# A hybrid SSD and RG-LRU layer on 8 cores: transposes of the chunk norms and the second norm by DMA in place of TensorE

## The diff under test

The transposes on TensorE, their PSUM buffers and ScalarE's copies go. The sync engine issues DMA transposes of 128x128 bf16 blocks from SBUF to SBUF instead: four for each of 32 chunks, eight for each of 16 tiles of the second norm. The chunk's tile gets a second buffer, taken from the scratch tile of ScalarE's squares; the squares are now written to the buffer that the norm will overwrite. The writer of a buffer waits until the DMA transposes of two chunks or tiles earlier have landed. The sync engine's list keeps its order, so the loads of `lv`, of the LRU's block weights and of `w_out` stand behind transposes.

```diff
-        gn_sb = carve(M_LW + 16 * KB, [128, 512], BF16)
-        junk_a = carve(M_LW + 17 * KB, [128, 512], BF16)
+        gn_sb = [carve(M_LW + 16 * KB + i * KB, [128, 512], BF16) for i in range(2)]
...
@@ sync engine
-            sp.wait_ge(s_ctr, 34)
-            sp.dma_start(out=lv, in_=lvec[:, :, :]).then_inc(s_lv, 16)
+            for q in range(1, 33):
+                g, c = (q - 1) // 16, (q - 1) % 16 + 1
+                if q == 18:
+                    sp.wait_ge(s_ctr, 34)
+                    sp.dma_start(out=lv, in_=lvec[:, :, :]).then_inc(s_lv, 16)
+                sp.wait_ge(s_gn, q)
+                for j in range(4):
+                    sp.dma_start(out=yT_ssd[:, g * 4 + j, (c - 1) * 128: c * 128], in_=gn_sb[q % 2][:, j * 128:(j + 1) * 128],
+                                 transpose=True).then_inc(s_yT[q % 2], 16)
...
+            for t in range(16):
+                sp.wait_ge(s_ub2, t + 1)
+                for kc in range(8):
+                    sp.dma_start(out=u2T[:, kc, t * 128:(t + 1) * 128], in_=ub2[t % 2][:, kc * 128:(kc + 1) * 128],
+                                 transpose=True).then_inc(s_u2T[t % 2], 16)
+
             sp.wait_ge(s_olmm, 32)
...
@@ TensorE: gn_transposes and n2_transposes with their calls are gone, and in y_diag
-                if c == 1 and g == 1:
-                    pe.wait_ge(s_yT, q - 1)
-                elif q >= 3:
-                    pe.wait_ge(s_yT, q - 2)
...
@@ TensorE, before the LRU's gates
-            pe.wait_ge(s_yT, 32)
+            for i in range(2):
+                pe.wait_ge(s_yT[i], 1024)
...
@@ TensorE, feed-forward part
                     if q == 0:
-                        pe.wait_ge(s_u2T, 4 * tg + 4)
+                        for i in range(2):
+                            pe.wait_ge(s_u2T[i], 128 * (2 * tg + 2))
...
@@ VectorE, chunk_norm
-                if q >= 2:
-                    dve.wait_ge(s_tp, q - 1)
-                dve.scalar_tensor_tensor(out=gn_sb, in0=t1_sb[c % 2], ...
+                dve.scalar_tensor_tensor(out=gn_sb[q % 2], in0=t1_sb[c % 2], ...
...
@@ VectorE, apply2
                 if t >= 2:
-                    dve.wait_ge(s_tp2, t - 1)
+                    dve.wait_ge(s_u2T[t % 2], 128 * (t // 2))
                 dve.scalar_tensor_tensor(out=ub2[t % 2], in0=h1[:, t, :], ...
...
@@ ScalarE, chunk_rstd (yt_copy and u2_copy with their calls are gone)
-                act.activation(out=junk_a, in_=t1_sb[c % 2], func=AF.Square, ...
+                if q >= 3:
+                    act.wait_ge(s_yT[q % 2], 64 * ((q - 1) // 2))
+                act.activation(out=gn_sb[q % 2], in_=t1_sb[c % 2], func=AF.Square, ...
```

More of the change, by code:

```diff
@@ L268, in build @@
         s_gn = sem("gn_ready")
-        s_tp = sem("gn_transposed")
-        s_yT = sem("yT_written")
+        s_yT = [sem("yT_written%d" % i) for i in range(2)]
         s_x1mm = sem("inproj_x1_mm")
@@ L319, in build @@
         s_ub2 = sem("norm2_ub")
-        s_tp2 = sem("norm2_transposed")
-        s_u2T = sem("u2T_written")
+        s_u2T = [sem("u2T_written%d" % i) for i in range(2)]
         s_nwf = sem("nwf_in")
@@ L870, in y_diag @@
                 mm.then_inc(s_ymm, 1)
[L872 to L881, removed]
             for g in range(2):
@@ L898, in _ @@
                         conv_unit(g, e)
-                    if g == 1 and i == 1:
-                        gn_transposes(0, 16)
                 pe.wait_ge(s_cv, 30 * (g + 1))
@@ L917, in _ @@
                         segments(g, k + 1, 1)
-                    if k >= 2:
-                        gn_transposes(g, k - 1)
                     if k + 1 <= 16:
@@ L1024, in _ @@
             lru_conv(0)
-            gn_transposes(1, 16)
             pe.wait_ge(s_me_dve, 1)
@@ L1045, in _ @@
                 lru_gates(2 * p + 1)
[L1048 to L1054, removed]
             for slot in range(NPF):
@@ L1068, in _ @@
                     gram(slot // 2 + 2)
-                if slot % 2 == 1 and slot >= 5:
-                    n2_transposes(slot // 2 - 2)
             step = 0
@@ L1098, in _ @@
                         mm.then_inc(s_umf, 1)
-                        if step in (1, 3):
-                            n2_transposes(14 + step // 2)
                         step += 1
@@ L1231, in chunk_norm @@
                 dve.wait_ge(s_rsz, q)
-                if q >= 2:
-                    dve.wait_ge(s_tp, q - 1)
-                dve.scalar_tensor_tensor(out=gn_sb, in0=t1_sb[c % 2], scalar=stat[:, 5, c:c + 1], in1=nws_bc[:, g * 512:(g + 1) * 512], op0=ALU.mult,
+                dve.scalar_tensor_tensor(out=gn_sb[q % 2], in0=t1_sb[c % 2], scalar=stat[:, 5, c:c + 1], in1=nws_bc[:, g * 512:(g + 1) * 512], op0=ALU.mult,
                                          op1=ALU.mult).then_inc(s_gn, 1)
@@ L1368, in _ @@
             dve.scalar_tensor_tensor(out=lm, in0=zm[:, 0], scalar=1.0, in1=bc16(hc8), op0=ALU.add, op1=ALU.mult).then_inc(s_me_dve, 1)
-            dve.wait_ge(s_yT, 32)
             dve.scalar_tensor_tensor(out=im, in0=zm[:, 1], scalar=1.0, in1=xm, op0=ALU.add, op1=ALU.mult).then_inc(s_me_dve, 1)
@@ L1561, in chunk_rstd @@
                 act.wait_ge(s_t1c, q)
-                act.activation(out=junk_a, in_=t1_sb[c % 2], func=AF.Square, accum_out=stat[:, 3, c:c + 1]).then_inc(s_sq, 1)
+                if q >= 3:
+                    act.wait_ge(s_yT[q % 2], 64 * ((q - 1) // 2))
+                act.activation(out=gn_sb[q % 2], in_=t1_sb[c % 2], func=AF.Square, accum_out=stat[:, 3, c:c + 1]).then_inc(s_sq, 1)
                 act.wait_ge(s_sq, q)
@@ L1566, in chunk_rstd @@
                 act.activation(out=stat[:, 5, c:c + 1], in_=stat[:, 4, c:c + 1], func=AF.Exp, scale=-0.5).then_inc(s_rsz, 1)
[L1568 to L1572, removed]
             def fill_copy(g, m):
@@ L1627, in _ @@
                         conv_unit(g, e)
-                    if g == 1 and i == 1:
-                        yt_copy(0, 16)
                 for k in range(17):
@@ L1639, in _ @@
                         decays(g, k + 1, 1)
-                    if k >= 2:
-                        yt_copy(g, k - 1)
                     if k >= 1:
@@ L1652, in _ @@
                         act.activation(out=lt[0], in_=lt[0], func=AF.Ln, bias=1.0).then_inc(s_lc_act, 1)
-            yt_copy(1, 16)
             act.wait_ge(s_me_dve, 3)
@@ L1685, in _ @@
             lru_rstd(1)
-            def u2_copy(t):
-                act.wait_ge(s_tp2, t + 1)
-                act.activation(out=u2T[:, :, t * 128:(t + 1) * 128], in_=Pb[7].rearrange("p (k m) -> p k m", k=8), func=AF.Copy).then_inc(s_u2T, 1)
             for t in range(16):
@@ L1697, in _ @@
                     lru_rstd(t + 2)
-                if t >= 2:
-                    u2_copy(t - 2)
             step = 0
@@ L1710, in _ @@
                         act.activation(out=sgb[step % 2], in_=P[step % 2][:, :], func=AF.Silu).then_inc(s_sg, 1)
-                        if step in (1, 3):
-                            u2_copy(14 + step // 2)
                         step += 1
```

## The program it belongs to

```python
u = rmsnorm(h, norm1_w)                              # [2064, 1024] for each sequence
z, xbc, dt_raw, g_lru, x_lru = split(u @ w_in)
# ssd_mixer, in chunks of 128 tokens, 2 groups of 512 columns
g = (y * silu(z)).reshape(bsz, seqlen, 2, 512)
y_ssd = rmsnorm(g, ssd_norm_w.reshape(2, 512))       # one norm per chunk and group
y_lru = rglru_mixer(g_lru, x_lru, ...)
h = h + concat([y_ssd, y_lru]) @ w_out
u = rmsnorm(h, norm2_w)                              # the second norm, 16 tiles of 128 tokens
h = h + (silu(u @ w_gate) * (u @ w_up)) @ w_down
out = rmsnorm(h, final_norm_w)[:, 16:]
```

## Where the time went without the edit

| what | value |
|---|---|
| time, median of 3 | 1178.14 us |
| fastest of 3 | 1175.5 us |
| the profiled execution's own time | 1178.85 us |
| span of the profiled core (slowest of 8) | 1177.2 us |
| TensorE matmul busy | 1102.3 us (94%) |
| VectorE busy | 573.2 us (49%) |
| ScalarE busy | 499.2 us (42%) |
| GpSimd busy | 271.5 us (23%) |
| chain that ended last, TensorE's share | 87% |

### One profiled run, no edit

How to read it: one execution, slowest core, us unless ns; L and a number is a source line. 1 busy time by engine, 2 the same in 40 slices (tenths; PEclk the granted TensorE clock), 3 DMA queues, 4 the chain that set the end, 5 groups by cost and what they waited for, 6 DMA issues and landing times.

```text
span 1177.2 us, 19061 instructions; the slowest of 8 cores (1167.4 to 1177.2 us)
## 1 busy us (share of the span) xinstructions
PE 1102.3 (94%) x6354; PEld 534.7 (45%) x6354; DVE 573.2 (49%) x780; ACT 499.2 (42%) x899; POOL 271.5 (23%) x265
## 2 busy tenths in 40 slices
PE   1899989999899998989999999999999999999997
PEld 1455455544455553434445554444444444444443
DVE  3653258730378836767665563333333333334444
ACT  4526656654466639898813352111111111113443
POOL 6900058820377741333220000000000000000000
PEclk9999989999899989999999999999999999999999
DMA  9742200000402253110385009103500090001112
GB/s 189 167 80 37 37 1 2 2 1 1 57 4 35 33 164 56 18 19 0 126 207 107 1 1 146 35 0 41 95 1 1 7 155 1 1 1 54 72 72 89
DMA packets 41660, 62.22 MB, mean 53 GB/s; under 512 B 5456, under 2 KB 31056, under 8 KB 41568
## 3 DMA queue, kind: packets, MB, share of 16 engines
q0 software_dynamic: 29920, 28.87, 17.0%
q1 hardware_dynamic: 11648, 32.14, 8.5%
HBM read 81.49 MB, written 8.39 MB: 76 GB/s over the span
## 4 chain that ended last, share of the span: by engine, by line
PE 87%; DVE 4%; DMA 3%; issue 3%; ACT 2%; DVEq 0%; SPq 0%; ACTq 0%; POOLq 0%
PE P L1090 13%; PE P L1096 13%; PE P L1112 12%; PE P L1003 5%; PE P L995 5%; PE P L787 5%; PE P L699 4%; PE P L973 4%; PE P L771 4%; PE P L806 4%; PE P L692 3%; DMA arena<-w_in 3%; PE P L942 3%; PE P L951 2%; PE P L956 2%
## 5 line engine op out<-in xcount | busy, mean ns | idle before, releaser
L1710 ACT ACTIVATE arena<-P 128x512 f32<-128x512 f32 x88 | 52.6, 597 | 341.0 <-PE P L1090 340.9
L1448 DVE TENSOR_TENSOR arena<-arena,P 128x512 bf16<-128x512 f32 x88 | 60.5, 688 | 238.4 <-PE P L1096 227.4
L1090 PE MATMUL P<-arena 128*128 128x512 bf16 x704 | 166.3, 379 | 0.5 <-DVE arena L1416 0.5
L1096 PE MATMUL P<-arena 128*128 128x512 bf16 x704 | 166.3, 379 | 0.0
L1112 PE MATMUL P<-arena 128*128 128x512 bf16 x704 | 158.0, 378 | 3.9 <-DVE arena L1456 2.9
L1456 DVE TENSOR_TENSOR arena<-arena,P 128x512 f32<-128x512 f32 x128 | 87.6, 687 | 56.5 <-PE P L1112 56.1
L1112 PEld LDWEIGHTS P<-arena 128*128 128x128 bf16 x704 | 64.6, 97 | 94.7 <-issue 29.3
L1096 PEld LDWEIGHTS P<-arena 128*128 128x128 bf16 x704 | 68.9, 98 | 83.1
L1090 PEld LDWEIGHTS P<-arena 128*128 128x128 bf16 x704 | 68.7, 98 | 83.0 <-issue 0.6
L1467 ACT ACTIVATE arena<-arena 128x1024 bf16<-128x1024 f32 (+1 forms) x49 | 51.7, 1056 | 91.8 <-DVE arena L1416 56.5
L659 POOL DMA_DIRECT2D arena<-w_gate x4 | 3.7, 914 | 331.2 <-PE P L1112 222.2
(11 more groups left out here) (194 smaller groups left out, 1717.5 us busy)
## 6 DMA issues: line engine op xcount, KB each, us to landing
arena<-x SPq DMA_DIRECT2D x32, 512.0 KB, 6.8
out<-arena SPq DMA_DIRECT2D x16, 512.0 KB, 2.6
arena<-w_in POOLq DMA_DIRECT2D x12, 512.0 KB, 5.9
arena<-w_out SPq DMA_DIRECT2D x8, 512.0 KB, 6.5
arena<-w_in POOLq DMA_DIRECT2D x3, 1024.0 KB, 15.0
arena<-w_gate POOLq DMA_DIRECT2D x2, 1536.0 KB, 15.4
arena<-w_up POOLq DMA_DIRECT2D x2, 1536.0 KB, 23.9
arena<-w_down POOLq DMA_DIRECT2D x2, 1536.0 KB, 31.0
```

Of the source, the lines that this page charges most:

```text
L1090: mm = pe.matmul(P[bg][:, :], lhsT=wgs[sl][:, kc, f * 128:(f + 1) * 128], rhs=u2T[:, kc, tg * 512:(tg + 1) * 512], start=kc == 0, stop=kc ...
L1096: mm = pe.matmul(P[bu][:, :], lhsT=wus[sl][:, kc, f * 128:(f + 1) * 128], rhs=u2T[:, kc, tg * 512:(tg + 1) * 512], start=kc == 0, stop=kc ...
L1448: dve.tensor_tensor(out=hb[:, f, :], in0=sgb[step % 2], in1=P[2 + step % 2][:, :], op=ALU.mult).then_inc(s_hf, 1)
L1710: act.activation(out=sgb[step % 2], in_=P[step % 2][:, :], func=AF.Silu).then_inc(s_sg, 1)
```

## Measured

New time over old: 1.0887, so slower.

The changed kernel takes 1280.66 us, the kernel before 1177.25 us in the same comparison: a ratio of 1.0887, 95% interval 1.086 to 1.0915. It is slower by about 103 us. The time lies in the range given, but the sum gave 1221 us, 43 us more than before; 103 us more came, 2.4 times that.

The account below looks back on a forecast made before the run. The prediction took TensorE to set the pace, with 87% of the chain of waits. It summed 1178 + 55 (late feed-forward start) - 12 (saved before it) = 1221 us, range 1152 to 1305.

Parts of the forecast that it names:

- the sum: Whole kernel: 1178 us before, plus 55 for the late feed-forward start, minus 12 saved before it, gives 1221 us.
- The price of a transpose: Sync engine's queue: one 32 KB DMA transpose estimated at 1.3 us, between bounds of 0.16 and 1.8 us.
- The second norm's wait: Second norm: eight transposes take 10.4 us a tile; last application 59 us later, feed-forward part starts some 55 us late.
- The LRU's block weights: LRU: its block weights load behind the last chunk's transposes, charged some 4 us.
- Chunks stand that: Chunk stage: four transposes take 5.2 us against a chunk of 6 to 8 us, with two buffers.
- the 14.6 that the prediction's terms give the chunks: Chunk stage: 7 us from transposes taken off TensorE, plus a third of its waits there.
- for nothing visible: Chunks' transposes on TensorE: 12.7 us of waits without visible cause, beside 10.1 for the norm; a third may be gained.
- its own terms, 7 + 7.6 - 4: Ahead of the output projection: chunks' transposes 7 us, a third of their waits, less 4 for LRU loads; about 12 saved.
- The gain on the other side: Whole kernel: transposes overlap under 0.54 us each, nothing waits, about 18 us gained, about 1158 us; chance of faster 0.2.

## Afterwards

### Why the prediction was right about the direction and wrong about the size

**The main cause.** Each DMA transpose holds the sync engine's queue for about 1.2 us at the median, whether it moves 32, 128 or 256 KB (1.23, 1.19, 1.23 us), and the change issues 256 of them from one list that also carries loads. With the second norm's 128 written as 16, one for each tile, the kernel took 1190.6 us instead of 1280.7; with the chunks' 128 written as 32 as well (48 instead of 256, the same bytes), 1172.7 us. With the two loads behind the transposes moved out of their way as well, it took 1156.4 us, 1.6% less than the kernel before.

**The price of a transpose: right, in part by luck.** No row of the kernel before had one. The prediction put it between 0.16 us, the share of 32 KB in a 512 KB store, and 1.8 us, the landing of a small load, and took 1.3 us; nothing in the rows fixed a place between bounds that lie elevenfold apart. Measured are 1.23 us in the queue, with 0.04 us between two. The landing, 2.4 us at the median, is a different time and lies above both bounds. The Trainium skill, "VectorE: DVE Perf Modes", "The three transpose paths", has 1309 ns for a 128x128 bf16 block by DMA; the trace's 1233 ns in the queue is 6% less, while the data landed 2.4 us after the issue.

**The second norm's wait: right, and well sized.** The prediction had VectorE's last application of the second norm 59 us later, since eight transposes at 10.4 us a tile are slower than 16 applications in 90 us, with two buffers. Measured from the start of the output projection, the last one came at 707.7 - 576.5 = 131.2 us before and at 777.9 - 586.7 = 191.2 us after: 60.0 us later. For VectorE's first feed-forward operation the prediction had 55 us. In the changed kernel with VectorE's wait for the final norm's weights moved out of its way, it came 191.3 us after the start of the output projection, and in the kernel before 135.0 us: 56 us later.

**The load behind the last transposes: missing, and the largest miss.** The prediction started the feed-forward part as soon as VectorE had its last tile. But the sync engine loads the final norm's weights only after the transposes of all 16 tiles, the last of them issued at 797.2 us, and this load took 12.3 us. VectorE waits for it ahead of all feed-forward work, although the weights are used only in the last group of weight columns. It stood 31.9 us. With this wait alone moved to the first use the kernel took 1244.5 us, 0.029 of the time before less, or 34 us. The load itself took 6.4 us before: now GpSimd's loads of the next feed-forward weights, 4.5 MB issued from 779.9 us on, were in flight beside it; how much of its 12.3 us is theirs was not tested. The kernel showed the order, and its trace already had a wait of 2.5 us for this load; the sum didn't follow the list past the transposes, and the account of the loads behind transposes that came with the change left this one out.

**The LRU's block weights: seen, but mis-sized.** The prediction charged 4 us, for one chunk's transposes and the loads. Measured from the last chunk's norm (written at 414.9 us) to the landing of the last load (427.9 us) it was 13 us: 1.5 until the queue came to the chunk's four transposes, 5.2 for them, 2.1 to issue the four loads and 4.2 to land. TensorE, with its work of the chunks done, stood 16.4 us for these loads, and the LRU stage grew by 17.6 us. With the loads alone put ahead of the last two chunks' transposes the kernel took 1266.8 us, about 11 us less by the ratios (give or take some 6 us).

**"Chunks stand that": wrong.** The prediction set four transposes, 5.2 us, against chunks of 6 to 8 us. In the first of the two groups of chunks, in the kernel before, the 16 norms started between 170.4 and 253.1 us, 5.5 us apart, and they would have come faster with less work on TensorE: with one transpose for each chunk they came 5.0 us apart, with four 5.4. The waits of the sync engine's queue (SPq, at L455) for a norm in the changed kernel, from 155 to 300 us (us in total, times, longest):

```profile
SPq L455 <- DVE arena L1212: 113.1, 2, 112.3
```

The 112.3 us lie ahead of the first chunk's transposes, so through the rest of the group it waited for 0.8 us: the queue set the pace. In the second group the norms came 6.0 us apart before, 6.2 with four transposes and 5.8 with one. There a third load counts, which the prediction put at nothing: the load of `lv`, the LRU's constants, stood behind the transposes of the group's first chunk. VectorE waited for it in the changed kernel, and no more with one transpose for each chunk:

```profile
DVE arena L1237 <- DMA arena<-lvec: 4.1, 1, 4.1
```

The chunk stage won 3 us with four transposes for each chunk and 14 us (260.2 to 246.0) with one.

That these 14 us are near the 14.6 that the prediction's terms give the chunks is partly luck. It took 7 us for the transposes and a third of 22.8 us of waits, of which 12.7 were "for nothing visible" at L880, the chunks' transposes of the kernel before. They are for the most part idle time ahead of TensorE's weight loads (PEld); its matmuls (PE) waited 10.1 and 0.3 us:

```profile
PEld P L880 <- issue: 12.4, 12, 2.5
...
PE P L880 <- DVE arena L1234: 10.1, 10, 2.4
...
PE P L880 <- issue: 0.3, 1, 0.3
```

**What the misses add up to.** Ahead of the output projection the sum had 12 us less than before (its own terms, 7 + 7.6 - 4, make 10.6); chunks and LRU took 14.6 us more (-3.0 + 17.6), so 26.6 us are missing there. From there to the end it had 55 us more, and 87.8 came (46.0 + 41.8); the 32.8 us between are about the 31.9 us of the wait for the final norm's weights. 1221 + 26.6 + 32.8 = 1280.4 us; 1280.7 us were measured. This divides the miss by stages; what shows the causes are the runs with one thing moved.

**The gain on the other side: right in size, not under its condition.** The prediction gave 18 us if the transposes were quick, below 0.54 us for a block, and 1158 us as the time. One instruction for eight blocks is 0.15 us of the queue for a block, one for four 0.30, so the condition held; yet the time with this alone was 1172.7 us, as the two loads still stood behind transposes. Only with them moved as well was it 1156.4 us. By stages on the profiled cores, the chunks then gained 17.0 us and the output projection 6.0 (131.0 to 125.0, where 7 were forecast); the LRU lost 2.7.

### What to carry to other kernels

A DMA transpose is paid for by the instruction in its issuer's queue, so write as many blocks as a tile has into one instruction, and compare the count of instructions times 1.23 us with the period in which tiles would come once the change has made the rest faster: here 5.2 us of queue for a chunk were below the 5.5 us of the first group before the change, but above the 5.0 us that it reached with one transpose for each chunk. Before work is put into the list of an engine that also issues loads, follow the list to the end: every load behind the new work comes as late as the queue is behind, and a wait at the head of a stage for something used at its end turns that into a stall of the whole chain.

### What the runs showed of the hardware

One transpose of eight 128x128 blocks held the sync engine's queue as long as one of a single block, 1232 against 1233 ns, and landed after 3.1 instead of 2.4 us. The Trainium skill, "DMA: Bandwidth & Descriptors", "Rules for kernel authors", says that transfers under 64 KB are mostly overhead and should be joined; the trace agrees for transposes, with 32 KB and 256 KB at the same price in the queue.

Landings were not steady: while the feed-forward weights were loaded beside them, transposes took up to 10.9 us to land, and one of a whole tile up to 19.5 us. That cost VectorE one wait of 6.1 us in the kernel with one transpose for each tile of the second norm; which transfer held them was not settled.

TensorE came back slowly from the wait for the final weights. The chain of the changed kernel behind that wait:

```profile
811.97 3.57 PE P L1078 x8
815.54 2.00 PE P L1072 x8
817.54 1.73 PE P L1078 x8
```

Its first eight matmuls took 3.57 us, the second eight 2.00, the third 1.73. In the 51.7 us before, it had been busy for 11.0 us, and the mean granted clock of that stretch was 0.60, so it ran there for a part of the time at 1.2 GHz instead of 2.4. Over the output projection, where it waited for VectorE, the granted clock was 0.88, and 0.99 before the change. What the lower clock cost beside the waits was not separated.
